# Gate and shift rows of the modulation taken from TensorE transposes of the column tile instead of a DRAM round trip

### What is the reference?

```python
mod = jax.nn.silu(c) @ w_ada + b_ada                       # 9 x 6144
sh1, sc1, gt1, sh2, sc2, gt2 = jnp.split(mod[:, None, :], N_MOD, axis=-1)
h = rmsnorm(x, norm1_g) * (1.0 + sc1) + sh1
mix, new_buf, new_state = token_mixer(h, ...)              # w_in: 1024 x 9216, pooling, retention,
x = x + gt1 * mix                                          # two up projections, w_out
h = rmsnorm(x, norm2_g) * (1.0 + sc2) + sh2
x = x + gt2 * moe(h, ...)                                  # 32 experts, top 4
...
y = rmsnorm(x, final_norm_g)
```

### Which lines change?

The bias of all modulation columns is now added when they are taken into `modT` (`take_columns`), so `b_rows` and its 8 DMAs go, and so does the round trip through `kept_rows` (4 stores, 3 loads). Instead TensorE turns 16 chunks of `modT` to rows behind up projection step 0 (`mod_rows_turned`), spreads the prompt's shift over 128 partitions with two matmuls behind step 2 (`prompt_spread`) and the samples' shift with two behind step 3 (`sample_spread`); ScalarE copies the results out of PSUM with 8 copies. `sum_squares(0)` moves from behind the second `w_ada` chunk to behind the first. In `scaled_turned` the matmul that sums the squares moves behind the transposes.

```diff
@@ sbuf
-        b_rows = [at(f"b_rows{b}", [P, COL], misc + 2048 * b) for b in range(2)]
...
-        g_final = new("g_final", [P, D])
+        shift_rows = new("shift_rows", [NB, D])
+        g_final = at("g_final", [P, D], top[0] - size([NB, D]))
@@ TensorE
             for at_load, (kind, p) in enumerate(order):
                 if kind == "ada":
                     ada_rows(at_load, p)
-                    if p == 1:
+                    if p == 0:
                         pe.wait_ge(vec_copied, 1)
                         sum_squares(0)
+                    elif p == 1:
                         pe.wait_ge(x_copied, KC)
                         old_inputs_turned()
...
+            def mod_rows_turned():
+                for g in range(4):
+                    for k in range(4):
+                        mm = turn(ps[0:NB, 4 + g, k * P:(k + 1) * P], modT[:, (40, 44, 24, 28)[g] + k, :])
+                    mm.then_inc(mod_turned, 1)
+
             def shifts_routed():
+                pe.wait_ge(mod_rows, 4)
                 pe.wait_ge(route_in, 32)
...
-            def shifts_spread():
+            def prompt_spread():
                 pe.wait_ge(sw_ready, 1)
+                for h in range(2):
+                    nc.tensor.matmul(ps[:, 5 + h, :], const("selc", NB)[:, 0:P], shift_rows[:, h * COL:(h + 1) * COL],
+                                     start=True, stop=True).then_inc(spread_rows, 1)
                 for t, (t0, n) in enumerate(TILES):
                     mm = nc.tensor.matmul(ps[0:n, 7, t * E:(t + 1) * E], const("selc", NB)[:, t0:t0 + n], sw[:], start=True, stop=True)
                 mm.then_inc(spread_rows, 1)
+
+            def sample_spread():
+                pe.wait_ge(mod_rows, 6)
+                for h in range(2):
+                    nc.tensor.matmul(ps[0:TS, 4 + h, :], const("selc", NB)[:, TP:T], shift_rows[:, h * COL:(h + 1) * COL],
+                                     start=True, stop=True).then_inc(spread_rows, 1)
...
-                    if n == 1:
+                    if n == 0:
+                        mod_rows_turned()
+                    elif n == 1:
                         shifts_routed()
                     elif n == 2:
-                        shifts_spread()
+                        prompt_spread()
+                    elif n == 3:
+                        sample_spread()
             pe.wait_ge(up_taken, KC)
-            pe.wait_ge(rows_back, 48)
+            pe.wait_ge(mod_rows, 8)
             pe.wait_ge(rb_taken, 1)
 
             def scaled_turned(k):
                 pe.wait_ge(xs_ready, k + 1)
                 pe.wait_ge(xs_sample, k + 1)
-                pe.wait_ge(sq_ready, KC + k + 1)
                 nc.tensor.matmul(ps[0:E, 6, 0:T], routew[:, k, :], xs[:, k, :], start=(k == 0), stop=(k == KC - 1))
-                nc.tensor.matmul(ps[E:2 * E, 6, 0:T], ones[:, 0:E], sq[:, k % 2, :], start=(k == 0), stop=(k == KC - 1)).then_inc(xs_used, 1)
                 for t in range(2):
                     turn(ps[:, 2 * t + k // 4, (k % 4) * P:(k % 4 + 1) * P], xs[:, k, t * P:(t + 1) * P])
                 if k == KC - 1:
                     pe.wait_ge(x1_ready, KC - 1)
                 for c in {3: range(4), KC - 1: range(4, KC)}.get(k, ()):
                     turn(ps[0:TS, 7 if c < 4 else 4, (c % 4) * P:(c % 4 + 1) * P], xs[:, c, TP:T])
+                pe.wait_ge(sq_ready, KC + k + 1)
+                nc.tensor.matmul(ps[E:2 * E, 6, 0:T], ones[:, 0:E], sq[:, k % 2, :], start=(k == 0), stop=(k == KC - 1)).then_inc(xs_used, 1)
@@ ScalarE
+            for g in range(4):
+                act_e.wait_ge(mod_turned, g + 1)
+                half = slice(g % 2 * COL, (g % 2 + 1) * COL)
+                nc.scalar.copy((gate_rows, shift_rows)[g // 2][:, half], ps[0:NB, 4 + g, :]).then_inc(mod_rows, 1)
+            for h in range(2):
+                act_e.wait_ge(spread_rows, h + 1)
+                nc.scalar.copy(sh_rows[:, h * COL:(h + 1) * COL], ps[:, 5 + h, :]).then_inc(mod_rows, 1)
+            for h in range(2):
+                act_e.wait_ge(spread_rows, h + 4)
+                nc.scalar.copy(sh_sample[:, h * COL:(h + 1) * COL], ps[0:TS, 4 + h, :]).then_inc(mod_rows, 1)
@@ VectorE
             def stage_rows(b, ready):
                 dve.wait_ge(ada_ready, ready)
-                if b == 0:
-                    cp(mod_stage[b][:], ps[:, 4 + b, :]).then_inc(ada_staged, 1)
-                else:
-                    dve.wait_ge(rows_biased, 16 * 8)
-                    tt(mod_stage[b][:], ps[:, 4 + b, :], b_rows[b - 1][:], ALU.add).then_inc(ada_staged, 1)
+                cp(mod_stage[b][:], ps[:, 4 + b, :]).then_inc(ada_staged, 1)
...
-            dve.wait_ge(rows_kept, 64)
             for h in range(HEADS):
                 take_state(2 * h)
...
-                    dve.wait_ge(spread_rows, 1)
+                    dve.wait_ge(spread_rows, 3)
@@ GpSimd
-            for g in range(8):
-                pool.dma_start(b_rows[g // 4][GROUP * (g % 4):GROUP * (g % 4 + 1)],
-                               b_ada[:, 2 * D + g * COL:2 * D + (g + 1) * COL].broadcast_to([GROUP, COL])).then_inc(rows_biased, 16)
...
-            pool.wait_ge(ada_staged, 3)
-            for g in range(4):
-                kind, half = g // 2, g % 2
-                pool.dma_start(kept_rows[kind, :, half * COL:(half + 1) * COL], mod_stage[1 + kind][GROUP * (2 + half):GROUP * (2 + half) + NB]).then_inc(rows_kept, 16)
...
-            pool.wait_ge(rows_kept, 64)
-            pool.wait_ge(in_ready, 4 * IN_BLOCKS)
-            pool.dma_start(sh_rows[:], kept_rows[0, 0:1].broadcast_to([P, D])).then_inc(rows_back, 16)
-            pool.dma_start(sh_sample[:], kept_rows[0, 1:NB]).then_inc(rows_back, 16)
             pool.wait_ge(o_normed, 1)
-            pool.dma_start(gate_rows[:], kept_rows[1]).then_inc(rows_back, 16)
```

More of the change, by code:

```diff
@@ L117, in trunk_kernel @@
     moe_rows = nc.dram_tensor("moe_rows", (T, D), F32, kind="Internal").ap()
-    kept_rows = nc.dram_tensor("kept_rows", (2, NB, D), F32, kind="Internal").ap()
     ctx = ExitStack()
@@ L330, in trunk_kernel @@
         routes_ready, exp_in, exp_out, ranked = sem("routes_ready"), sem("exp_in"), sem("exp_out"), sem("ranked")
-        rows_biased, rows_kept, rows_back, shift_routed, sw_ready = sem("rows_biased"), sem("rows_kept"), sem("rows_back"), sem("shift_routed"), sem("sw_ready")
+        mod_turned, mod_rows, shift_routed, sw_ready = sem("mod_turned"), sem("mod_rows"), sem("shift_routed"), sem("sw_ready")
         spread_rows, rb_taken, late_in = sem("spread_rows"), sem("rb_taken"), sem("late_in")
@@ L1195, in stage_rows @@
                 dve.wait_ge(ada_ready, ready)
-                if b == 0:
-                    cp(mod_stage[b][:], ps[:, 4 + b, :]).then_inc(ada_staged, 1)
-                else:
-                    dve.wait_ge(rows_biased, 16 * 8)
-                    tt(mod_stage[b][:], ps[:, 4 + b, :], b_rows[b - 1][:], ALU.add).then_inc(ada_staged, 1)
+                cp(mod_stage[b][:], ps[:, 4 + b, :]).then_inc(ada_staged, 1)
             def take_columns(b):
                 dve.wait_ge(ada_turned, b + 1)
[L1204 to L1209, removed]
+                tt(modT[:, 16 * b:16 * b + 16, :].rearrange("p (g j) n -> p g j n", j=4),
+                   ps[:, ADA_TURNED[b], :].rearrange("p (j g n) -> p g j n", j=4, g=4)[:, :, :, 0:NB],
+                   vecT[:, 16 * b:16 * b + 16].rearrange("p (g j) -> p g j", j=4).unsqueeze(3).broadcast_to([P, 4, 4, NB]),
+                   ALU.add).then_inc(mod_ready, 1)
             stage_rows(0, ADA_FIRST)
```

### Where does the old version spend its time?

The page is one execution under the profiler, slowest core; times in us unless marked ns, Lnnn a source line. Parts: engine busy times, 40 slices in busy tenths (PEclk is TensorE's granted clock), DMA queues, the critical chain, the costliest instruction groups (busy, mean ns, idle before and its releaser), DMA issues.

```text
span 1562.4 us, 27392 instructions
## 1 busy us (share of the span) xinstructions
PE 1275.4 (82%) x10968; PEld 705.8 (45%) x10969; DVE 370.7 (24%) x743; ACT 205.6 (13%) x437; POOL 191.3 (12%) x296
## 2 busy tenths in 40 slices
PE   6999999988999899999966489576978666964593
PEld 3777887755887634443422134222333222321141
DVE  1023113342511423223221122212221122212123
ACT  4000222542100211111100001000110000000011
POOL 0240100110260001111101011010111001110010
PEclk9999999999999889999988789778999878877796
DMA  9776724999554567699999999999999999999994
GB/s 368 295 274 242 273 76 170 362 400 342 154 190 181 196 268 267 266 420 422 420 423 424 422 410 420 416 408 421 422 421 410 428 414 416 405 425 423 426 410 164
DMA packets 81369, 534.76 MB, mean 342 GB/s; under 512 B 7892, under 2 KB 13228, under 8 KB 54481
## 3 DMA queue, kind: packets, MB, share of 16 engines
q1 hardware_dynamic: 67330, 503.47, 78.8%
q0 software_dynamic: 13616, 29.91, 6.3%
q10 hardware_dynamic: 391, 0.93, 0.2%
HBM read 508.74 MB, written 28.09 MB: 344 GB/s over the span
## 4 chain that ended last, share of the span: by engine, by line
PE 54%; DMA 40%; DVE 4%; SPq 1%; issue 1%; ACT 0%; DVEq 0%; ACTq 0%; POOL 0%; POOLq 0%
DMA ring<-in_w_expert_in_dram 22%; PE ps L751 14%; PE ps L902 13%; DMA moe_ring<-in_w_expert_out_dram 11%; PE ps L924 10%; DMA vslot<-in_state_ret_dram 2%; PE ps L501 2%; PE ps L871 2%; DMA out_dram<-vslot 2%; PE ps L778 2%; PE ps L824 2%; PE ps L786 2%; PE ps L793 2%; DMA ring<-in_w_ada_dram 1%; PE ps L548 1%; DVE glu_l L1474 1%
## 5 line engine op out<-in xcount | busy, mean ns | idle before, releaser
L902 PE MATMUL ps<-ring,xgT 128*32 128x512 f32 x2352 | 322.7, 672 | 177.3 <-DMA ring<-in_w_expert_in_dram 177.3
L751 PE MATMUL ps<-hT,ring 128*128 128x264 f32 x1152 | 269.9, 392 | 6.7 <-DMA ring<-in_w_in_dram 6.7
L751 PEld LDWEIGHTS ps<-hT,ring 128*128 128x128 f32 x1152 | 219.6, 193 | 60.9 <-issue 19.6
L902 PEld LDWEIGHTS ps<-ring,xgT 128*32 128x32 f32 x2352 | 66.2, 117 | 315.5 <-DMA ring<-in_w_expert_in_dram 184.3
L924 PE MATMUL ps<-moe_ring,actT 128*32 128x256 f32 x3136 | 184.2, 384 | 4.6 <-DMA moe_ring<-in_w_expert_out_dram 4.1
L1461 DVE COPY xg<-ps 128x256 f32<-128x256 f32 x50 | 21.2, 425 | 548.6 <-PE ps L871 548.6
L924 PEld LDWEIGHTS ps<-moe_ring,actT 128*32 128x32 f32 x3136 | 100.7, 112 | 88.3 <-issue 20.6
L902 PE MATMUL ps<-moe_ring,xgT 128*32 128x512 f32 x784 | 93.7, 595 | 15.2 <-DMA moe_ring<-in_w_expert_in_dram 15.1
L1594 POOL CAST bias_sel<-ct 96x32 bf16 (+1 forms) x50 | 10.4, 208 | 654.7 <-issue 333.5
L871 PE MATMUL ps<-rows,picked 128*32 128x256 f32 (+1 forms) x1200 | 80.5, 382 | 1.6 <-ACT x_rows L1117 1.6
L1604 POOL DMA_INDIRECT moe_rows<-ostage,slot_u x49 | 76.9, 1569 | 36.6 <-issue 35.7
(11 more groups left out here) (270 smaller groups left out, 1116.7 us busy)
## 6 DMA issues: line engine op xcount, KB each, us to landing
ring<-in_w_expert_in_dram SPq DMA_DIRECT2D x96, 2048.0 KB, 12.1
moe_ring<-in_w_expert_out_dram SPq DMA_DIRECT2D x64, 2048.0 KB, 12.5
moe_ring<-in_w_expert_in_dram SPq DMA_DIRECT2D x32, 2048.0 KB, 14.0
ring<-in_w_in_dram SPq DMA_DIRECT2D x18, 2048.0 KB, 11.6
ring<-in_w_ada_dram SPq DMA_DIRECT2D x12, 2048.0 KB, 8.6
ring<-in_state_ret_dram SPq DMA_DIRECT2D x8, 1024.0 KB, 11.4
vslot<-in_state_ret_dram SPq DMA_DIRECT2D x8, 1024.0 KB, 13.0
out_dram<-ring POOLq DMA_DIRECT2D x8, 1024.0 KB, 9.0
```

The source lines that it names most:

```text
L751: mm = nc.tensor.matmul(ps[:, j, 0:T], ring[s][:, k, j * P:(j + 1) * P], hT[:, k, :], start=(k == 0), stop=(k == KC - 1))
L902: mm = nc.tensor.matmul(side(0, g), xgT[:, a, j * SLOTS:(j + 1) * SLOTS], w[:, a, g * COL:(g + 1) * COL], start=False, stop=(j == 3 and a ...
```

### How fast was the old version?

| | before |
|---|---|
| median of 3 runs | 1564.21 us (1563.01 to 1565.57) |
| profiled execution, time / span | 1564.21 us / 1562.4 us |
| TensorE matmul busy | 1275.4 us, 82% of the span |
| VectorE / ScalarE / GpSimd busy | 370.7 / 205.6 / 191.3 us |
| HBM read / written | 508.74 / 28.09 MB |
| chain that ended last | PE 54%, DMA 40%, DVE 4% |
| mean granted TensorE clock | 0.909 of full speed |

### What happened to the run time?

Run time went up by 0.9%.

The changed kernel takes 1579.28 us (median of 9 runs, 1570.0 to 1580.46), the kernel before, measured beside it, 1563.1 us: ratio 1.009, 95% interval 1.0068 to 1.0111. It is slower by 0.9%, some 14 us. (The ratio lies nearer the quotient of the means, 1.0089, than that of the medians, 1.0104; all 26 executions of the changed kernel on record, 1569.92 to 1586.55 us, have their median at 1577.5.) The profiled execution took 1579.36 us, with a span of 1577.6 us.

A forecast was written before the change was run, and what follows sets the result against it. The prediction took TensorE to bound the up projections (87.48 of 89 us busy); 6.6 us of new matmuls and stops plus 0.7 us in the output projection gave 7.3 us more, 1571.3 us, between 1567.8 and 1574.5.

The forecast's parts named there:

- TensorE's work stays the same: Output projection: TensorE's work unchanged, only the copy of the logits after the last step waits for six transposes, about 0.7 us more.
- The DRAM round trip cost nothing: Output projection: the three DRAM loads did not hold its first matmul, which waited 1.52 us for VectorE's last merge.
- The new matmuls: Up projections: 16 transposes 2.0 to 2.6 us, four spreading matmuls 3.5 us, two stops 0.5 us; sum 6.6 us.
- the two stops: Up projections: two new stops in TensorE's matmul stream add about 0.5 us.
- stores over four banks: Up projections: the 16 transposes take nearer 2.6 us than 2.0 with their stores spread over four banks.
- the tail behind the last step: Output projection: the logits' copy now waits for six transposes after the last step, about 0.7 us more.
- The early sum of squares brings nothing: First stage: no gain from the earlier sum of squares, as the first 37 us run at DMA share 0.98.
- The strongest way to the other side: First stage not purely transfer-bound: moved square sums win 4.8 us, end near 1560 us; faster by over 0.2% given 0.07.
- The expert stage moves as a whole: Expert stage: its stream starts only when routing is done, so whatever TensorE spends before it moves the whole end.

### Why was the prediction wrong?

The prediction gave 1571.3 us, 7.3 us slower (added to the 1564.21 us that it started from, that is 1571.5), nearly all of it for new matmuls on TensorE's path. The direction was right, and so was the place of one half: in the up projections TensorE is the bound, the kernel got slower, and 5.4 us of it are the new matmuls. The size was about half of what was measured, 1.009 of the kernel before or some 14 us, and 15.2 us in the traces. The largest part that it missed lies in the output projection, where it had said that TensorE's work stays the same: there the change parted two small matmuls, the router's and the sum of squares, that had run side by side in the time of one, and the stage took 5.2 us more.

**What the change costs.** In the traces the span grew by 15.2 us: 5.4 for the matmuls that now make the rows (16 transposes, and four that spread the shifts), 5.2 in the output projection because two matmuls that ran side by side were parted, 1.7 for a stretch of TensorE at half clock, 1.5 for a weight load that another engine's stores held up, and about 1.4 in small differences, 0.5 of them ahead of the up projections and 0.7 in the expert stage. Run by themselves, the rows' part took 1.0056 of the kernel before (1.0032 to 1.0081) and the move of the squares' matmul 1.0017 (1.0003 to 1.0032). Together that is 1.0073, under the 1.009 of the whole change, but not apart from it by these intervals.

**The DRAM round trip cost nothing.** The prediction said that TensorE never waited for the three loads. It is so: taking them away shortened no stretch. At the end of the up projections TensorE waited 1.5 us for VectorE's last merge both before and after.

**The new matmuls, 6.6 us forecast.** They took 1.75 us (transposes, 2.6 forecast), 1.82 and 1.81 us (spreads, 3.5 forecast), and the two stops, 0.5 us forecast, are within these; neither the 2.6 for stores over four banks nor the 0.5 had a row behind it. The half clock and the weight wait, 3.2 us together, were not in the sum. So this term came to 8.8 us. With the rows' part of the change alone the up projections took 100.4 us instead of 89.2, with a weight wait of 2.3 us there and a half clock behind it too.

- The half clock: behind the prompt's spread and the small matmuls of the routed shifts, 2.6 us of matmuls with 9 of the 128 rows in use, the granted clock was 0.50, and sixteen passes took 5.5 us instead of 3.8. It was there in all three profiled kernels with the two pieces together, and gone in the one with them in different steps (3.83 us). That is one execution, in which the prompt's spread also ran beside a weight load, so the parting is the likely cause and not a shown one.
- The weight wait: the prediction took the loads as ample, because DMA was busy only 0.47 of the time. But the load of the second half's weights can only be issued when its buffer comes free, in step 3, and its first reader stands 12.5 us behind the issue (10.5 us in the kernel before). The inserted matmuls and the half clock moved its issue from 448.2 to 453.9 us, while GpSimd, whose work on the expert biases began at 422.4 us instead of 423.8, sent its 1.08 MB of clearing stores at 454.1 us instead of 455.2. Before, the stores came 7 us behind the load; now both moved at once, and the load landed in 14.0 us instead of 9.7. With the stores held back it landed in 9.5 us, and the wait was gone.

**The output projection, "TensorE's work stays the same", 0.7 us forecast.** This is the step that failed. The prediction read the move of the squares' matmul as a change of order of equal work, and priced only the tail behind the last step. The router's matmul writes PSUM partitions 0 to 31 and the squares' 32 to 63, and in the trace of the kernel before they start at 503.29 and 503.30 us: the second was free. Parted by transposes, which use all 128, each takes its own 0.57 us. The step went from 4.50 to 5.25 us, 4.5 us over six steps. Ahead of the last step 0.4 us of that came back, as a wait of 0.98 us for its squares was gone, and the tail from the last step's router matmul to the ranking grew by 1.1 us, where the prediction had 0.7. With this move alone the stage took 49.2 us instead of 43.9, the same as in the changed kernel; with both matmuls moved behind the transposes but next to each other it took 44.4, so the parting costs and not the late place. In time, the parted pair took 5.8 us more than the late but adjacent pair (1565.42 against 1559.61 us), and 0.5 to 5.0 us more than the kernel before.

The Trainium skill, "TensorE: Matmul & The Clock Gate", part 3 on packing small matmuls, says that small matmuls placed in different tiles of the array run concurrently, and that the output's group of 32 PSUM partitions sets the column tile. This trace agrees, with starts 0.01 us apart.

**The early sum of squares brings nothing.** No gain was found: alone it took 1.0005 of the kernel before (0.9987 to 1.0024). The strongest way to the other side, a gain of 4.8 us in the first stage, is ruled out; a loss of 1 or 2 us is not. In the changed kernel TensorE waited 3.5 us for the fourth chunk of the modulation weights, took it at half clock (3.53 us instead of 1.92), and began the input projection at 39.2 us instead of 37.0, of which 0.5 us was left at the up projections. With the move alone the input projection began at 37.0, and in another kernel without the move at 38.0, so this start varies without it too.

**The expert stage moves as a whole.** It did: 1006.6 us against 1005.9, so what was lost ahead of it came through to the end. The reason given, that its stream of weights starts only when routing is done, is not what the trace shows: in the kernel before the first three 2 MB loads of expert weights were issued from 494.5 to 495.7 us, and three more up to 531.2. But no further one follows before the expert stage begins (DMA share 0.25 in the rest of the routing), and in the changed kernel the same six were issued later too, from 503.8 to 545.0 us.

### What carries over to other kernels?

Before you move a matmul of few output columns, look at the start times of its neighbours in the kernel as it is: if two start within 0.01 us, as here, one of them is free, and transposes put between them make it cost its full time in each turn. Where TensorE is the bound, a hidden DRAM round trip can be cheaper than transposes that do the same on TensorE, and a gap in DMA activity doesn't show that a load has slack: look at its issue, its landing and its first reader. Behind small matmuls that follow one another the clock can be lower, so look at the passes right behind them.

### What did the runs show of the hardware?

- The clock fell to 0.50 with TensorE busy without pause, behind 2.6 us of matmuls that use 9 rows (1.98 us of 512 columns, 0.67 us of 32); it stayed at full behind either piece alone (one execution), and behind 1.9 us of transposes with 9 columns. What in these matmuls the chip reacts to isn't settled by these runs.
- With stores of 1.08 MB on GpSimd's queue issued within 0.3 us of it, a 2 MB load on another queue landed in 14.0 and 14.8 us; with the stores 7 us later or held back it landed in 9.7 and 9.5 us.
- An alternation between matmuls of 32 and of 128 output partitions shows idle time of 0.17 to 0.43 us in weight loading at each change. The changed order has four changes per step instead of two, and 1.36 us of such idle time instead of 0.76. The Trainium skill, "TensorEngine Tiling (Array Packing)", key properties, says that a change of tiling mode drains the engine; these gaps fit that, but their share of the 0.75 us per step wasn't measured by itself.
